# Scores moved to PSUM banks of their own and ahead of the turned keys, own-token Grams moved behind, activation tables loaded by hand, in a hybrid RWKV-7 and gated-linear-attention step

## The chip, the cores and the metric

The kernel runs on all 8 cores of one Trainium2 chip. The metric is the device time of the slowest core in microseconds (us). A core has TensorE (PE in the profile, its weight loads PEld), VectorE (DVE), ScalarE (ACT), GpSimd (POOL) and SyncE (SP), which here only issues DMAs. Each engine works through its own instructions in order, and the engines meet at semaphores. PSUM is eight banks, `bank0` to `bank7`.

## The reference

One layer of a decoder step with two token mixers side by side, and an FFN behind them:

```python
proj = xn @ w_in                                  # xn = RMSNorm(h)
# RWKV-7, 16 heads of 64: per token, state S (value x key)
sa = S @ (-kk_t)
S  = S * w_t + outer(sa, kk_t * a_t) + outer(v_t, k_t)
o_t = S @ r_t
# gated linear attention, 4 heads: S = diag(alpha_t) S + outer(k_t, v_t); o_t = q_t S
h = h + (sigmoid(gA) * rwkv + sigmoid(gB) * gla) @ w_o
h = h + (silu(xn2 @ w_gate) * (xn2 @ w_up)) @ w_down   # xn2 = RMSNorm(h)
y = RMSNorm(h)
```

There are 1024 prompt tokens (D_MODEL 1024, one sequence) and 8 sample tokens, each of these with states of its own. All is float32.

## The kernel before

**Split of the work.** Core c computes the states over the whole prompt up to its own 128 tokens (its copy of the prompt is padded in front), and outputs for those 128 tokens and one sample token. After an input norm and the low-rank inputs come four heads of gated linear attention (loop over `h`, code names with `g_`), then eight pairs of RWKV heads (loop over `i`, pair 0 to pair 7), then `w_o`, the FFN and the final norm.

**A pair.** The recurrence is solved in 16 chunks of 64 tokens. For each chunk the within-chunk dependence is a strictly lower 64x64 matrix (`gram` of BE and AR0, masked into `GL`), whose inverse is wanted. Its 16x16 diagonal blocks are inverted on VectorE in another layout (`block_inverses`), and the data goes there and back through DRAM: `relay` on SP writes GL out, reads the blocks into `GB_`, waits for the inverses (`blocks_ready`), writes them out and reads them back as `BI` (semaphore `relay_c`). VectorE then spreads BI into `X_` (`x_dense`) and GpSimd into its transpose `Y` (`y_dense`). Two levels of block elimination follow (`LEVELS`), and then the chunk maps U, H, M, N (`AFTER`). The sixteen chunks are then chained in `chunk_step`, one small product and one VectorE update each, while the projections of the next pair (`projection`, the list `PRODUCTS`, sorted into slots) run in between.

**What stands between Gram and inverse.** In `chunk_products(i)` TensorE does, while the relay is away: turning (transposing) the values, queries and keys by tokens (`values_turned`, `queries_turned`, `keys_turned`), the Grams of the own tokens (`own_grams`), the mean sum of the pair before, the gate's projection G, the variance sum of the pair before, the score product KE with AR0 (`scores`, masked by VectorE into `AK0`), AK0 with the values (`solved`, copied by ScalarE to `RH`), and then 16 steps of the next pair's key projection (`keys`, three 128x342 products each) into banks 0 and 1, the bonus sum, and two steps more (`KEYS_FIRST`). The scores and the solved values use banks 0 and 1, which the turned values, mean and variance use as well.

**Order.** It is written out by hand on every engine. On VectorE the masks of the scores stand behind `block_inverses(i)`, the spreading of X behind the bonus product. ScalarE's activation tables are loaded by automatic instructions (ACT_TABLE_LOAD) put ahead of each function that is not in the set last loaded: Ln and the Exp behind it load one each.

## Time and profile before

| | |
|---|---|
| time before | 1187.76 us, median of 2 runs (1184.57 to 1190.96) |
| the profiled execution's own time | 1189.94 us |
| its span, slowest core (core 1) | 1187.9 us (cores: 1175.0 to 1187.9) |
| TensorE busy | 1025.1 us, 86% |
| VectorE busy | 463.9 us, 39% |
| ScalarE busy | 353.9 us, 30% |
| GpSimd busy | 134.8 us, 11% |
| chain that ended last | PE 66%, DVE 14%, DMA 9%, ACT 5%, issue 3%, SP's queue 2% |
| granted TensorE clock, core 1 | 0.910 of full speed, mean |

The span runs from the first to the last instruction of the core; the execution's time lies 2 us above it. The chain that ended last is followed back from the last instruction, at each step to what released it. "PEclk" in a row is the granted clock as a share of full speed: 1.00 is 2.4 GHz and 0.50 is 1.2 GHz. In time, the gated heads take the stretch from 80 to 323 us, the eight pairs from 320 to 1023 us (82 to 86 us each in the middle), the output part the rest.

### The profile page before, as it was taken

Reading aid. Unit: us, or ns where it says so; the run is one execution under the profiler, and the core shown is the slowest. Engines: PE = TensorE matmul, PEld = TensorE weight load, DVE = VectorE, ACT = ScalarE, POOL = GpSimd, SP = SyncE. Lnnn points to the kernel's source line nnn. Section 1 sums busy time; section 2 is a strip of 40 time slices with the busy share of each in tenths; the row PEclk is TensorE's granted clock in tenths of the full one; section 3 lists DMA queues with packets and bytes.
Section 4 is the critical chain, followed back from the end, with each engine's and each line's share of the span. In section 5 each row is a group of like instructions: output and inputs, shape, how many; then the busy total and the mean of one; then the engine's idle time right before and its main releaser. Section 6 shows DMA issues by size and latency. Waiting matters only on the chain.

```text
span 1187.9 us, 27278 instructions; the slowest of 8 cores (1175.0 to 1187.9 us)
## 1 busy us (share of the span) xinstructions
PE 1025.1 (86%) x12400; PEld 897.9 (76%) x12400; DVE 463.9 (39%) x1044; ACT 353.9 (30%) x577; POOL 134.8 (11%) x84
## 2 busy tenths in 40 slices
PE   5589999999787997997988979979979967689996
PEld 3479696969667967877777769769678756589996
DVE  0631606060434454544544463554544543210001
ACT  5332424242242143251340441440431420120001
POOL 0000000000221022031031121211220200000000
PEclk9599898989897998998998999989989877599998
DMA  8040302030113012031121111130120045269841
GB/s 241 4 158 1 115 7 92 29 102 1 52 56 59 3 58 58 3 80 38 41 41 38 57 34 29 57 60 3 57 59 3 11 126 191 51 193 332 286 156 59
DMA packets 73619, 90.22 MB, mean 76 GB/s; under 512 B 54160, under 2 KB 56416, under 8 KB 71328
## 3 DMA queue, kind: packets, MB, share of 16 engines
q1 hardware_dynamic: 72416, 85.84, 24.7%
q0 software_dynamic: 1088, 2.64, 0.8%
q8 instruction: 98, 1.61, 0.6%
q14 instruction: 17, 0.14, 0.0%
HBM read 80.06 MB, written 8.40 MB: 74 GB/s over the span
## 4 chain that ended last, share of the span: by engine, by line
PE 66%; DVE 14%; DMA 9%; ACT 5%; issue 3%; SPq 2%; DVEq 0%; ACTq 0%
PE bank L562 66%; ACT phase L1010 3%; DMA gram_relay<-phase 3%; DMA kept<-in_w_gu 2%; DMA phase<-gram_relay 2%; DVE phase L1406 1%; ACT L1010 1%; DVE x_low L1295 1%; DVE phase L1509 1%; DVE phase L1298 1%; DVE phase L1473 1%; DVE phase L1470 1%; DMA phase<-in_w_glo 1%; DVE phase L1478 1%; DVE phase L1474 1%
## 5 line engine op out<-in xcount | busy, mean ns | idle before, releaser
L562 PE MATMUL bank<-phase,kept 64*64 64x64 f32 (+2 forms) x2368 | 217.2, 280 | 69.2 <-DVE kept L1514 41.4
L562 PE MATMUL bank<-phase 64*64 64x64 f32 (+3 forms) x4504 | 226.0, 237 | 41.8 <-DVE phase L1426 14.2
L562 PEld LDWEIGHTS bank<-phase 64*64 64x64 f32 (+3 forms) x4504 | 179.7, 143 | 94.8 <-issue 49.0
L562 PEld LDWEIGHTS bank<-phase,kept 64*64 64x64 f32 (+1 forms) x2368 | 189.5, 184 | 80.5 <-DVE kept L1514 42.5
L562 PE MATMUL bank<-kept 128*128 128x129 f32 (+5 forms) x816 | 159.7, 333 | 8.4 <-DVE kept L1458 4.2
L562 PEld LDWEIGHTS bank<-kept 128*128 128x128 f32 (+3 forms) x816 | 109.1, 191 | 48.1 <-issue 29.0
L562 PE MATMUL bank<-x_high,wk_high 128*128 128x342 f32 x312 | 109.9, 352 | 24.0 <-DVE x_low L1295 21.3
L1010 ACT ACTIVATE phase<-bank,kept 128x342 f32<-128x342 f32 (+2 forms) x120 | 63.1, 537 | 155.4 <-PE bank L562 152.4
L562 PE MATMUL bank<-x_low,wk_high 128*128 128x342 f32 x312 | 103.8, 333 | 0.0
L562 PE MATMUL bank<-x_high,wk_low 128*128 128x342 f32 x312 | 103.0, 330 | 0.0
L1010 ACT ACTIVATE phase<-phase 128x1025 f32<-128x1025 f32 (+4 forms) x93 | 77.2, 836 | 71.8 <-DVE phase L1618 39.0
L562 PE MATMUL bank<-kept,phase 64*64 64x64 f32 (+2 forms) x2072 | 91.2, 227 | 4.4 <-DVE kept L1540 4.0
L562 PEld LDWEIGHTS bank<-kept,phase 64*64 64x64 f32 (+2 forms) x2072 | 83.6, 142 | 8.9 <-DVE kept L1540 5.7
L562 PEld LDWEIGHTS bank<-x_high,wk_high 128*128 128x128 f32 x312 | 62.1, 199 | 31.5 <-issue 14.1
L562 PE MATMUL bank<-x_high,wv_high 128*128 128x342 f32 x216 | 79.4, 367 | 0.0
L1010 ACT ACTIVATE phase<-bank 128x512 f32<-128x512 f32 (+1 forms) x102 | 46.0, 478 | 110.8 <-PE bank L562 100.8
L1010 ACT ACT_TABLE_LOAD x56 | 71.8, 1283 | 18.5 <-DVE phase L1401 17.0
L562 PE MATMUL bank<-wv_high,x_high 128*128 128x256 f32 x256 | 72.5, 283 | 3.5 <-ACT phase L1077 3.3
L562 PE MATMUL bank<-wv_high,x_low 128*128 128x256 f32 x256 | 71.9, 281 | 0.0
L562 PE MATMUL bank<-wv_low,x_high 128*128 128x256 f32 x256 | 71.6, 280 | 0.0
L562 PE MATMUL bank<-x_low,wv_high 128*128 128x342 f32 x216 | 70.3, 325 | 0.0
L562 PE MATMUL bank<-x_high,wv_low 128*128 128x342 f32 x216 | 69.7, 323 | 0.0
(150 smaller groups left out, 1201.7 us busy)
## 6 DMA issues: line engine op xcount, KB each, us to landing
kept<-in_w_gu SPq DMA_DIRECT2D x44, 512.0 KB, 20.1
kept<-in_w_pair SPq DMA_DIRECT2D x32, 512.0 KB, 4.9
kept<-in_w_d SPq DMA_DIRECT2D x8, 1408.0 KB, 10.4
kept<-in_w_gla SPq DMA_DIRECT2D x8, 1024.0 KB, 5.2
phase<-in_xT SPq DMA_DIRECT2D x8, 513.0 KB, 9.8
kept<-in_w_gla SPq DMA_DIRECT2D x8, 512.0 KB, 5.8
gram_relay<-phase SPq DMA_DIRECT2D x16, 256.0 KB, 3.9
kept<-in_w_o SPq DMA_DIRECT2D x8, 512.0 KB, 11.2
```

Source lines behind the costliest of these rows:

```text
L562: return nc.tensor.matmul(out, lhsT, rhs, start=start, stop=stop)
L1010: return nc.scalar.activation(out, in_, func, bias=bias, scale=scale)
L1295: V_.tensor_tensor(XL[:, kt, :], XR[:, kt, :], XH[:, kt, :].bitcast(F32), ALU.subtract).then_inc(x_lo, 1)
L1298: V_.scalar_tensor_tensor(XR[:, kt, 0:TS], XR[:, kt, 0:TS], GAINS[:, 0, kt:kt + 1], N_RS, ALU.mult, ALU.mult).then_inc(xn_ready, 1)
L1406: V_.tensor_tensor_scan(B, CON[:, C_RR:C_RR + T], B, 0.0, ALU.mult, ALU.add).then_inc(ldr, 1)
L1470: step(V_.tensor_tensor(tmp, GB8[:, :, k, k + 1:8].unsqueeze(3).to_broadcast([P, 2, n, k]), X8[:, :, k, 0:k].unsqueeze(2).to_broadcast([P, ...
L1473: step(V_.tensor_tensor(below, below, tmp, ALU.subtract))
L1474: step(V_.tensor_tensor(tmp3, L21.unsqueeze(2).to_broadcast([P, 8, 8, 8]), XI[:, 0:8, 0, 0:8].rearrange("p k b -> p b k").unsqueeze(1).to_ ...
L1478: step(V_.tensor_tensor(tmp3, XI[:, 8:16, 0, 8:16].unsqueeze(2).to_broadcast([P, 8, 8, 8]), PW.rearrange("p k b -> p b k").unsqueeze(1).to ...
L1509: V_.tensor_tensor(GL[:, cs, :], by_chunks(3 + hf), over(CON[:, C_MG:C_MG + CR], 8), ALU.mult).then_inc(gram_ready, 1)
```

## The change

It does four things. Names in the order rows below: L562 (L569 after) is the helper `mm`; L791, L799, L823 (L798, L808, L831 after) are the turnings of values, queries and keys; `64x64` products with `phase,kept` in them are scores or solved values, `128x129` ones head sums or G, and `x_high,wk_high` the next pair's keys.

1. Scores and solved values get banks 5 and 6 and semaphores of their own (`scores_done`, `scores_ready`, `solved_done`, `solved_ready`). The scores run behind the first turned queries, their masks on VectorE ahead of the block inverses, the solved values behind the mean sum. The turned queries use banks 7 and 3, the turned keys 4, 7, 3 and 4.
2. The own tokens' Grams move behind the first eight steps of the next pair's keys, into banks 7 and 3; their masks on VectorE move behind the block inverses.
3. ScalarE's tables are loaded by hand (`tables`): set 6 holds both Ln and Exp, set 0 Exp and Tanh, set 18 Silu. This leaves 31 table loads where there were 56.
4. The eight input-load semaphores serve the weight units of the output part as well.

```diff
-TOKENS_BANK = (3, 4, 6, 5)
+QUERIES_BANK = (7, 3)
+TOKENS_BANK = (4, 7, 3, 4)
+SCORES_BANK = (5, 6)
+OWN_GRAM_BANK = (7, 3)
...
                 def scores():
-                    for b in range(2):
-                        pe.wait_ge(out_of[b], JOB[b, ("KA", i)] - 1)
-                    for b, last in enumerate(gram((0, 1), KE)):
-                        last.then_inc(done[b], 1)
+                    pe.wait_ge(ke_ready, i + 1)
+                    for last in gram(SCORES_BANK, KE):
+                        last.then_inc(scores_done, 1)
...
                 values_turned(0)
                 queries_turned(0)
+                scores()
                 queries_turned(1)
                 values_turned(1)
-                own_grams()
                 keys_turned(0)
+                pe.wait_ge(pw["G"], i * 16 + 16)
+                for kt in range(KT):
+                    own(("G", i), kt, W_G)
                 keys_turned(1)
                 if i:
                     head_sums(("mean", i - 1), O)
-                pe.wait_ge(pw["G"], i * 16 + 16)
-                for kt in range(KT):
-                    own(("G", i), kt, W_G)
+                pe.wait_ge(out_of[1], JOB[1, ("VT", i)])
+                solved(0)
+                solved(1)
                 keys_turned(2)
                 keys_turned(3)
                 if i:
                     pe.wait_ge(var_sq, i)
                     head_sums(("var", i - 1), OS)
-                scores()
-                solved(0)
-                solved(1)
-                keys(range(2 * KT))
+                keys(range(KT))
+                own_grams()
+                keys(range(KT, 2 * KT))
...
+            def tables(which):
+                nc.scalar.add_instruction(mybir.InstLoadActFuncSet(
+                    name=nc.get_next_instruction_name(), act_func_set_id=which, ins=[], outs=[]))
...
                     f(A, A, ACT.Copy, bias=1.0).then_inc(rate_ready, 1)
+                    tables(LN_EXP)
...
+                tables(EXP_TANH)
                 for vt in range(VT):
                     act.wait_ge(done[2], JOB[2, ("g gate", h, vt)])
                     f(TGB[:, vt, :], bank[2][:, 0:NO], ACT.Tanh, scale=0.5).then_inc(out_of[2], 1)
+                tables(LN_EXP)
                 act.wait_ge(g_ops, h + 1)
```

The turned queries had banks 5 and 6 before (`bank[5 + hf]` in `queries_turned`). `KT` is 8.

**TensorE, pair 3, from the values on.** Before:

```order
L791 MATMUL bank<-kept,phase 128x128 [waits bank1_evacuated,bank0_evacuated]
L791 MATMUL bank<-kept,phase 128x128 x3
L799 MATMUL bank<-kept,phase 128x128 x8
L791 MATMUL bank<-kept,phase 128x128 [waits bank2_evacuated]
L791 MATMUL bank<-kept,phase 128x128 x3
L562 MATMUL bank<-phase 64x64 [waits query_transposes_ready,gram_keys_ready]
L562 MATMUL bank<-phase 64x64 x3
L562 MATMUL bank<-phase,kept 64x64 x4
```

After:

```order
L798 MATMUL bank<-kept,phase 128x128 [waits bank1_evacuated,bank0_evacuated]
L798 MATMUL bank<-kept,phase 128x128 x3
L808 MATMUL bank<-kept,phase 128x128 x4
L569 MATMUL bank<-phase,kept 64x64 [waits gram_keys_ready]
L569 MATMUL bank<-phase,kept 64x64 x31
L808 MATMUL bank<-kept,phase 128x128 [waits gram_ready]
L808 MATMUL bank<-kept,phase 128x128 x3
L798 MATMUL bank<-kept,phase 128x128 [waits bank2_evacuated]
L798 MATMUL bank<-kept,phase 128x128 x3
L831 MATMUL bank<-kept 128x128 [waits gram_ready]
```

The 32 score products now stand between the two halves of the turned queries and wait for nothing that comes later than the Gram's mask; the own tokens' Grams are gone from here.

**TensorE, pair 3, up to the next pair's first key step.** Before:

```order
L823 MATMUL bank<-kept,phase 128x128 [waits query_transposes_ready]
L823 MATMUL bank<-kept,phase 128x128 x3
L823 MATMUL bank<-kept,phase 128x128 [waits own_gram_ready]
L823 MATMUL bank<-kept,phase 128x128 x3
L562 MATMUL bank<-kept 128x129 [waits bank1_evacuated,centred_square_ready]
L562 MATMUL bank<-phase,kept 64x64 [waits bank1_evacuated,bank0_evacuated]
L562 MATMUL bank<-phase,kept 64x64 x31
L562 MATMUL bank<-phase,kept 64x64 [waits bank0_evacuated]
L562 MATMUL bank<-phase,kept 64x64 x15
L562 MATMUL bank<-phase,kept 64x64 [waits bank1_evacuated]
L562 MATMUL bank<-phase,kept 64x64 x15
L562 MATMUL bank<-x_high,wk_high 128x342 [waits bank0_evacuated,pair_weights_low_ready]
```

After:

```order
L569 MATMUL bank<-kept 128x129 [waits bank1_evacuated]
L569 MATMUL bank<-phase,kept 64x64 [waits scores_ready,bank0_evacuated,bank1_evacuated]
L569 MATMUL bank<-phase,kept 64x64 x15
L569 MATMUL bank<-phase,kept 64x64 [waits scores_ready,bank1_evacuated]
L569 MATMUL bank<-phase,kept 64x64 x15
L831 MATMUL bank<-kept,phase 128x128 [waits query_transposes_ready]
L831 MATMUL bank<-kept,phase 128x128 x3
L831 MATMUL bank<-kept,phase 128x128 [waits transposes_ready]
L831 MATMUL bank<-kept,phase 128x128 x3
L569 MATMUL bank<-kept 128x129 [waits bank1_evacuated,centred_square_ready]
L569 MATMUL bank<-x_high,wk_high 128x342 [waits bank0_evacuated,pair_weights_low_ready]
```

The scores and solved values stood last ahead of the keys, with a wait for VectorE's masks between them; now the solved values are ahead of the last two turned keys and the keys follow the variance sum.

**ScalarE, pair 1, between the rates and the keys' norm.** `kept<-bank,kept 128x131` is T0R, the receptance's half of the mix, which VectorE waits for. Before:

```order
L1010 ACTIVATE phase<-bank,kept 128x341 [waits bank2_done]
L1010 ACTIVATE phase<-phase 128x1025 [waits bank2_evacuated,bank1_evacuated,bank0_evacuated]
L1010 ACTIVATE kept<-bank,kept 128x131 [waits receptance_done]
L1010 ACT_TABLE_LOAD [waits bank2_evacuated,bank1_evacuated]
L1010 ACTIVATE phase<-phase 128x1025 [waits bank0_evacuated]
L1010 ACT_TABLE_LOAD
L1010 ACTIVATE phase<-phase 128x1025 [waits k_square_logs_ready]
```

After:

```order
L1021 ACTIVATE phase<-bank,kept 128x341 [waits bank2_done]
L1021 ACTIVATE phase<-phase 128x1025 [waits bank2_evacuated,bank1_evacuated,bank0_evacuated]
L1017 ACT_TABLE_LOAD
L1021 ACTIVATE kept<-bank,kept 128x131 [waits receptance_done]
L1021 ACTIVATE phase<-phase 128x1025 [waits bank2_evacuated,bank1_evacuated,bank0_evacuated]
L1021 ACTIVATE phase<-phase 128x1025 [waits k_square_logs_ready]
```

One load instead of two, and it stands ahead of T0R where both stood behind it.

## Rows read from the trace of the kernel before

**Rows 1.** the page's groups: executions, busy us, mean ns, idle before

```profile
L1010 ACT ACT_TABLE_LOAD x56 | 71.8, 1283 | 18.5 <-DVE phase L1401 17.0
```

**Rows 2.** chain of waits, pair 3: start us, us, what

```profile
627.79 0.61 DVE kept L1514
628.45 12.46 PE bank L562 x114
...
640.93 0.30 DVE kept L1538
```

**Rows 3.** VectorE in order of time, pairs 0, 6, 7: X spread from the relay

```profile
389.63 1.21 DVE L1540 TENSOR_TENSOR kept<-phase,kept 128x1024 f32<-128x1024 f32 x1
...
889.87 1.22 DVE L1540 TENSOR_TENSOR kept<-phase,kept 128x1024 f32<-128x1024 f32 x1
...
971.16 1.23 DVE L1540 TENSOR_TENSOR kept<-phase,kept 128x1024 f32<-128x1024 f32 x1 [2.35 <-DMA phase<-inverse_relay]
```

**Rows 4.** GpSimd in order of time, pairs 0, 3, 6, 7: Y spread from the relay

```profile
383.67 1.89 POOL L537 TENSOR_TENSOR phase<-phase,kept 128x1024 f32<-128x1024 f32 x1 [13.34 <-DMA phase<-inverse_relay]
...
634.74 1.89 POOL L537 TENSOR_TENSOR phase<-phase,kept 128x1024 f32<-128x1024 f32 x1 [14.67 <-DMA phase<-inverse_relay]
...
882.76 1.89 POOL L537 TENSOR_TENSOR phase<-phase,kept 128x1024 f32<-128x1024 f32 x1 [14.51 <-DMA phase<-inverse_relay]
...
971.22 2.92 POOL L537 TENSOR_TENSOR phase<-phase,kept 128x1024 f32<-128x1024 f32 x1 [28.60 <-DMA phase<-inverse_relay]
```

**Rows 5.** TensorE in order of time, pair 3: turned keys' end, first next keys

```profile
620.20 0.39 PE L562 MATMUL bank<-kept 128*128 128x129 f32 x2
...
632.05 0.65 PE L562 MATMUL bank<-x_high,wk_high 128*128 128x342 f32 x1
```

**Rows 6.** TensorE in order of time: 64 products with X, pairs 2 and 7

```profile
563.91 2.08 PE L562 MATMUL bank<-kept,phase 64*64 64x64 f32 x64
...
972.44 3.68 PE L562 MATMUL bank<-kept,phase 64*64 64x64 f32 x64 [3.96 <-DVE kept L1540]
```

**Rows 7.** stretches of one us: engines' busy us, then PEclk, DMA share, GB/s

```profile
371.00:372.00 1.00, 0.50 (x36) 0.36 (x27) 0.84 (x5) 0.10 (x1) 0.00 (x0) 1.00 0.00 0
374.00:375.00 1.00, 0.00 (x0) 0.00 (x0) 0.93 (x3) 0.00 (x0) 0.00 (x0) 0.65 0.00 0
...
1003.00:1004.00 1.00, 1.00 (x31) 1.00 (x29) 0.00 (x0) 0.00 (x0) 0.00 (x0) 0.50 0.00 0
```

**Rows 8.** VectorE in order of time, pairs 3 and 7: last N product taken

```profile
665.16 0.69 DVE L1574 TENSOR_TENSOR phase<-bank,phase 128x512 f32<-128x512 f32 x1 [1.05 <-PE bank L562]
...
1007.28 0.69 DVE L1574 TENSOR_TENSOR phase<-bank,phase 128x512 f32<-128x512 f32 x1 [2.42 <-PE bank L562]
```

**Rows 9.** VectorE in order of time, pair 4, where the receptance is mixed

```profile
678.38 0.35 DVE L1392 SCALAR_TENSOR_TENSOR kept<-bank,kept 128x128 f32<-128x128 f32 x1 [0.64 <-ACT kept L1010]
```

**Rows 10.** chain of waits, pair 4, after it

```profile
679.52 11.55 PE bank L562 x99
```

**Rows 11.** chain of waits, first table load on it

```profile
26.41 1.28 ACT L1010
```

**Rows 12.** ScalarE in order of time: gated attention's first head, kernel's end

```profile
128.50 0.28 ACT L1010 ACTIVATE phase<-bank 128x129 f32<-128x129 f32 x1 [3.44 <-PE bank L562]
129.39 0.37 ACT L1099 COPY phase<-bank 128x256 f32<-128x256 f32 x1 [0.61 <-PE bank L562]
...
1177.52 1.28 ACT L1010 ACT_TABLE_LOAD   x1
1178.81 0.31 ACT L1010 ACTIVATE phase<-phase 128x129 f32<-128x129 f32 x1
```

**Rows 13.** GpSimd in order of time, pair 0: low half of the keys' weights

```profile
367.98 2.35 POOL L500 TENSOR_TENSOR wk_low<-kept,wk_high 128x1024 fp32r<-128x1024 f32 x1 [14.72 <-ACT wk_high L1017]
```

**Rows 14.** VectorE in order of time, pairs 0 and 3: inverses' first step

```profile
369.85 0.72 DVE L1465 TENSOR_TENSOR phase<-kept,phase 128x128 f32<-128x128 f32 x1 [2.56 <-DMA phase<-gram_relay]
...
620.83 0.37 DVE L1465 TENSOR_TENSOR phase<-kept,phase 128x128 f32<-128x128 f32 x1 [2.72 <-DMA phase<-gram_relay]
```

More of the change, by code:

```diff
@@ L18 @@
 AX = mybir.AxisListType
+EXP_TANH, LN_EXP, SILU = 0, 6, 18
 CORES = 8
@@ L89, in job_list @@
             jobs += [(("mean", i - 1), (1,)), (("var", i - 1), (1,))]
-        jobs += [(("KA", i), (0, 1)), (("RH", i), (0, 1)), (("G", i), ONE), (("bonus", i), ONE)]
+        jobs += [(("G", i), ONE), (("bonus", i), ONE)]
     return jobs + [(("mean", NP - 1), (1,)), (("var", NP - 1), (1,))]
@@ L307, in hybrid_step @@
         RS = at(take(NO), NO)
-        x_loaded = [sem(f"x{kt}_loaded") for kt in range(KT)]
+        slot_loaded = [sem(f"slot{j}_loaded") for j in range(NU)]
+        x_loaded, u_loaded = slot_loaded[0:KT], slot_loaded
         ones_loaded, con_loaded, par_loaded = sem("ones_loaded"), sem("con_loaded"), sem("par_loaded")
@@ L364, in hybrid_step @@
         h_loaded = sem("h_loaded")
-        u_loaded = [sem(f"unit{j}_loaded") for j in range(NU)]
         d_loaded = [sem(f"down{j}_loaded") for j in range(ND)]
@@ L1094, in _ @@
                     pair_high(0, "V")
+                tables(EXP_TANH)
                 for vt in range(VT):
@@ L1097, in _ @@
                     f(TGB[:, vt, :], bank[2][:, 0:NO], ACT.Tanh, scale=0.5).then_inc(out_of[2], 1)
+                tables(LN_EXP)
                 act.wait_ge(g_ops, h + 1)
@@ L1141, in first_phase @@
                     f(A, A, ACT.Copy, bias=1.0).then_inc(rate_ready, 1)
+                    tables(LN_EXP)
                 if s == ENDS["W", 2] + 5:
@@ L1200, in second_phase @@
                     norm_square(i - 1)
+                for b in range(2):
+                    act.wait_ge(solved_done, i * 2 + b + 1)
+                    nc.scalar.copy(RH[:, 8 * b:8 * b + 8, :].rearrange("p c t -> p (c t)"), bank[SCORES_BANK[b]][:, :]
+                                   ).then_inc(solved_ready, 1)
                 keys_by_tokens(2)
+                keys_by_tokens(3)
                 if i:
                     norm_root(i - 1)
-                keys_by_tokens(3)
-                for b in range(2):
-                    act.wait_ge(done[b], JOB[b, ("RH", i)])
-                    nc.scalar.copy(RH[:, 8 * b:8 * b + 8, :].rearrange("p c t -> p (c t)"), bank[b][:, :]
-                                   ).then_inc(out_of[b], 1)
+                tables(EXP_TANH)
                 if i:
@@ L1223, in second_phase @@
                         mix(i + 1, "K", b, P_MUK)
+            tables(EXP_TANH)
             act.wait_ge(p_start, 1)
@@ L1233, in _ @@
                     second_phase(i)
+            tables(LN_EXP)
             norm_square(NP - 1)
@@ L1247, in _ @@
             inverse_rms(0)
+            tables(SILU)
             for ft in range(FT):
@@ L1250, in _ @@
                 f(HID[:, ft, :], bank[(KT + 2 * ft) % NB][:, 0:NO], ACT.Silu).then_inc(silu_ready, 1)
+            tables(LN_EXP)
             for m in range(KT):
@@ L1510, in second_phase @@
                                      ).then_inc(gram_ready, 1)
-                def scores(b):
-                    cs = slice(8 * b, 8 * b + 8)
-                    dve.wait_ge(done[b], JOB[b, ("KA", i)])
-                    V_.tensor_tensor(AK0[:, cs, :], by_chunks(b), over(CON[:, C_MK:C_MK + CR], 8), ALU.mult
-                                     ).then_inc(out_of[b], 1)
                 if i:
@@ L1520, in second_phase @@
                 first_phase(i, SLOTS + 1)
+                for b in range(2):
+                    cs = slice(8 * b, 8 * b + 8)
+                    dve.wait_ge(scores_done, i * 2 + b + 1)
+                    V_.tensor_tensor(AK0[:, cs, :], by_chunks(SCORES_BANK[b]), over(CON[:, C_MK:C_MK + CR], 8), ALU.mult
+                                     ).then_inc(scores_ready, 1)
                 dve.wait_ge(out_of[2], JOB[2, ("V", i)])
                 V_.tensor_scalar(VD, IDS, V[:, T:TS], None, ALU.mult).then_inc(smp_in, 1)
+                if i:
+                    centre(i - 1)
+                block_inverses(i)
                 dve.wait_ge(own_gram, i + 1)
@@ L1525, in second_phase @@
                 for e in range(2):
-                    last = V_.tensor_tensor(OG_[:, :, e, :], bank[OWN_BANK[e]][:, 0:2 * CR]
+                    last = V_.tensor_tensor(OG_[:, :, e, :], bank[OWN_GRAM_BANK[e]][:, 0:2 * CR]
                                             .rearrange("p (g t) -> p g t", t=CR), own_masks, ALU.mult)
                 last.then_inc(own_taken, 1)
-                if i:
-                    centre(i - 1)
-                block_inverses(i)
-                scores(0)
-                scores(1)
                 if i:
```

47 lines of the change are left out of this document (24 added, 23 removed).

## The prediction

> **What bounds the kernel now.** I read the page's shares first: TensorE is busy 86% of the span, so the question is where it stands still or does work that something waits for. The chain of waits answers that for a pair. In pair 3 the block inverses end at 627.79 us; the chain then goes not to the relay but to the score mask on VectorE, 12.46 us of TensorE (solved values, sixteen key steps, bonus sum), and the bonus product at 640.93 [rows 2]. Only behind that does VectorE spread X. The relay's data were there long before: GpSimd, which waits for the same data and for nothing else, starts on Y at 634.74 [rows 4]. The same distance shows in pairs 0 to 6: X is started at 389.63 against Y at 383.67 in the first of them, 889.87 against 882.76 in the last [rows 3, 4]. The seven distances are 5.96, 5.78, 5.76, 6.40, 6.12, 4.76 and 7.11 us, 41.9 together; only in pair 7, which has no keys of a next pair, both start on the relay (971.16 and 971.22). So each pair has a queue on TensorE that outlasts the relay, after TensorE had stood still waiting for the inverses: turned keys and variance sum end by 621, the first key step comes at 632.05 [rows 5].
>
> The second cost is on ScalarE: 56 table loads of 1283 ns [rows 1]. Eleven of them lie on the chain, from 26.41 us to 1177.52 [rows 11, 12]: two in the input norm, one in gated head 0, two in pair 0's key norm, and two each in the last pair's norm, the FFN's norm and the final norm.
>
> **The change part by part.**
>
> *Keys before the relay's return: 41.9 us less.* Without the score mask behind the inverses, TensorE needs no VectorE result between the turned keys and key step 8. The block inverses' end stays where it is, and X starts when the relay lands, as Y does. For this the keys and the bonus must be done by then. From the turned keys' end, 620.2 plus 0.4 [rows 5], the scores and solved values that come before them add about 1.2 and 2.1 us at full clock (for the second see [rows 6]), and the own Grams 0.5 less: keys start at about 623.2. Before, 48 key products took from 632.05 to 640.7, of which 1.6 us at half clock; at full clock that is about 7.6 us. Keys, own Grams and two last steps end near 632.7, bonus included; its input is ready at 630.2, 2.4 us behind the inverses. The relay lands at 634.74 and X is spread 1.2 us later, at 635.95. TensorE thus waits about 3.3 us, where before VectorE waited 10: the cover suffices by that much, and if it is gone each us costs a us. The waits that are next: the relay itself, which nothing here shortens, and Y, which GpSimd takes 2.92 us for when VectorE spreads X at the same time, as pair 7 shows, against 1.89 alone [rows 4]. TensorE asks for Y only behind 64 products with X and a key step, 2.6 us and the 1.2 us of the spreading; so it is not late.
>
> *Masks of the scores on VectorE* fall into its wait for the relay's first return and cost nothing as long as the mean sum is there by 620.8. By my count it is there at 620.1, which is close; the cost if it is not is a few tenths per pair, and I take 0.
>
> *GpSimd over the inverses: 2.1 us more.* On ScalarE the high half of the keys' weights moves behind one turned-keys copy and the later turned queries, some 1.3 us. GpSimd's low half then overlaps the inverses' start. Pair 0 shows that overlap: GpSimd from 367.98 for 2.35 us, the first step 0.72 us against 0.37 in pair 3 [rows 13, 14]. Six pairs by 0.35. Bounds: 0 and twice that.
>
> *Tables taken off the chain: 11 x 1.283 = 14.1 us less.* After a dropped load the next function starts where the load did: at the end the Exp starts 0.01 us behind the load [rows 12]. The Trainium skill, "ScalarE: Activation LUTs", section "What ACT_TABLE_LOAD costs", counts a drain on top, 2.66 us for each switch; by that the eleven would give 29.3 us and the forecast would be 15 us lower, but the row shows no such gap behind the load.
>
> *The new load ahead of T0R: 7.7 us more.* In pairs 0, 1, 2, 4, 5 and 6 VectorE waits for T0R on the chain (0.64 us in pair 4 at 678.38 [rows 9]), and behind it TensorE runs 11.55 us without a pause into the next Gram [rows 10]. A load ahead of T0R shifts all of it by 1.28. The loads that it replaces stood behind T0R, off the chain but for pair 0. In pairs 3 and 7 T0R was early and nothing is lost. Bounds: 0 and 8 x 1.28 = 10.3.
>
> *Loads in the gated heads: 3.3 us more.* The load behind the second gate Tanh starts at 128.78 and ends at 130.06; the copy behind it began at 129.39, on the chain [rows 12]. That is 0.69 in each of four heads, and the load ahead of the first Tanh ends some 0.18 late in three. The two loads saved at each head's end were hidden.
>
> *The new gap and the clock: 4.8 us more.* No row shows this gap. In pair 0 the clock fell at about 374.3 when TensorE had been still since 371.5 [rows 7], 2.8 us. The new gap is 3 to 4 us, so a fall is possible in each pair. Its price: 64 products with X take 3.68 us at half clock, 2.08 at full [rows 6], so 1.6, and at most as much again for the next 64, before it rises. I take 2.4 us in two pairs; bounds 0 and 7 x 3.2 = 22.4.
>
> Semaphores shared with the weight units cost nothing: they were waited for once each, at the start.
>
> Sum: 41.9 + 14.1 - 2.1 - 7.7 - 3.3 - 4.8 = 38.1. From the profiled execution's own 1189.94 us, 1151.8 us; the median of the runs lies 0.2% lower, so **1150 us**, 3.2% faster.
>
> **The rivals.** *The clock falls in every new gap.* For it: the gap is longer than the 2.8 us of rows 7. Against it: TensorE is dense before and behind. Price 12 to 17.6 us beyond the sum: 1162 to 1168.
>
> *The keys run at half clock.* Where the clock falls around the inverses, as before, the 48 key products take up to 7 us longer, which uses the 3.3 us and 3 to 4 more of each pair's 6: half of the 41.9 is lost, 1170. Against it: TensorE no longer stands still before the keys.
>
> *The order does not bind as I read it:* X's spreading stays late behind the bonus, whose input comes behind inverses, own masks and merge. Then the first term is zero and the tables nearly cancel their costs: 1187.
>
> *Slower: the clock stays down through the block elimination.* At 1003 us it is at 0.50 with TensorE busy all of the time [rows 7]. In pair 7 the stretch from X to the last N product lasts from 971.16 to 1007.28, in pair 3 from 640.93 to 665.16 [rows 2, 3, 8]: 36.1 against 24.2 us. With 11.9 us in each of seven pairs, 83 us, in place of the 4.8, the time is 1228. The change is slower than before once the clock costs over 6.1 us a pair (38.1 and 4.8 over seven), by over 2% from 9.5 us on. Against it: pair 7 lacks the key products that keep TensorE occupied.
>
> **How the numbers follow.** The forecast, 1138 to 1161, has 0.74; the clock in every gap 0.14, keys at half clock 0.06, the unbound order 0.03, slower 0.03. Low end 1136: no falls (4.8), no T0R cost (7.7), 2 us of the others. High end 1170 takes in both clock cases. Beyond lie some 12%. A measurement here tells about 2% from no change, that is 1164: faster 0.74 + two thirds of 0.14 + a little = 0.84; same 0.13; slower 0.03.
>
> **What would show it.** In the profile after: X and Y start together in all pairs; TensorE's key steps lie under the block inverses and a wait of 3 us stands ahead of the products with X; 31 table loads; VectorE's wait for T0R is about 1.9 us in five pairs; the output part is 7.7 us shorter. The forecast is wrong if block inverses start later than the relay's first return, if the granted clock is 0.50 where X is used, or if the bonus product still comes last.

## The result, and the profile after

The changed kernel takes 1175.7 us (median of 11 runs, 1172.53 to 1185.31) beside 1194.22 us of the kernel before in the same session (median of 10; the lowest is 1184.57). The ratio is **0.9877, 95% interval 0.9849 to 0.9905**: 1.2% faster, which is within the 2% that one measurement tells from no change, and outside the forecast range of 1136 to 1170. Its profiled execution took 1177.44 us, with a span of 1175.4. In a slower state of the chip some cores show a lower clock and the time is longer: ratios leave such runs out (here four of the ten before, 1215.6 us and above), and where a kernel below has no ratio, too few runs were free of it, and only stretches of its trace are compared.

The page of the kernel after, its busy shares and the granted clock in 40 slices, and the table loads from the list of its groups:

```profile
PE 1038.0 (88%) x12400; PEld 904.6 (77%) x12400; DVE 468.3 (40%) x1044; ACT 323.6 (28%) x552; POOL 141.7 (12%) x84
...
PEclk9599898989888999989988988999998887599999
...
L1017 ACT ACT_TABLE_LOAD x31 | 39.8, 1283 | 1.3 <-PEq L1731 0.8
```

25 of 56 loads [rows 1] are gone, yet TensorE is busy for 13 us longer (1025.1 us before), with the same 12400 matmuls. The work has not grown; it ran more slowly. Part of the chain of waits in pair 3 (start us, us, what), answering [rows 2], shows the change doing what it says and what came of it:

```profile
629.92 5.18 PE bank L569 x45
...
635.21 0.47 PE bank L569 x2
...
635.71 0.30 DVE kept L1558
...
636.06 1.21 PE bank L569 x6
637.27 3.75 issue
641.02 9.00 PE bank L569 x192
```

The bonus product (L1558) now comes 4 us ahead of X, and TensorE stands still for 3.75 us (2.64 to 4.82 us over the pairs and cores, 3.48 in the median). VectorE and GpSimd, in order of time, start X and Y together (before, they were 4.76 to 7.11 us apart in pairs 0 to 6 [rows 3, 4]):

```profile
639.70 1.23 DVE L1560 TENSOR_TENSOR kept<-phase,kept 128x1024 f32<-128x1024 f32 x1 [3.69 <-DMA phase<-inverse_relay]
```

```profile
639.74 2.93 POOL L544 TENSOR_TENSOR phase<-phase,kept 128x1024 f32<-128x1024 f32 x1 [14.39 <-DMA phase<-inverse_relay]
```

TensorE in order of time: the 64 products with X take 3.68 us, which before only pair 7 showed [rows 6].

```profile
641.02 3.68 PE L569 MATMUL bank<-kept,phase 64*64 64x64 f32 x64 [3.75 <-issue]
```

Stretches of two us (engines' busy us, then PEclk, DMA share, GB/s), answering [rows 7]: the clock is at its lower level, 1.2 GHz or 0.50, from just before 640 us, inside the gap that ends at 641.02; and a second time from about 677 us, behind a short stop of TensorE for VectorE's result.

```profile
638.00:640.00 2.00, 0.00 (x0) 0.00 (x0) 0.30 (x1) 0.00 (x0) 0.26 (x1) 0.95 0.78 249
640.00:642.00 2.00, 0.98 (x18) 1.01 (x20) 0.92 (x1) 0.00 (x0) 2.00 (x1) 0.50 0.02 6
...
646.00:648.00 2.00, 2.00 (x63) 2.00 (x62) 0.00 (x0) 0.00 (x0) 0.00 (x0) 0.85 0.00 0
674.00:676.00 2.00, 1.50 (x6) 0.59 (x4) 1.93 (x4) 1.16 (x2) 0.00 (x0) 1.00 0.00 0
676.00:678.00 2.00, 1.62 (x12) 0.83 (x12) 0.61 (x3) 1.93 (x3) 0.00 (x0) 0.83 0.60 129
678.00:680.00 2.00, 2.00 (x9) 0.93 (x10) 0.70 (x2) 1.90 (x2) 0.76 (x1) 0.50 0.97 391
```

That stop, in TensorE's rows in order of time, is where a chunk step waits for VectorE, which is busy with the decay scan and the steps queued behind it:

```profile
676.38 0.33 PE L569 MATMUL bank<-phase 64*64 64x64 f32 x4 [0.88 <-DVE phase L1449]
```

**Where the time went.** Five VectorE instructions cut each pair into stretches: AR1, the first step of the block inverses, the copy that ends the block inverses, the spreading of X, and the first addition of the own products (L1600). I took their starts on all eight cores, for each core the sum over pairs 0 to 6, and then the median of the cores. A "fall" is a place where the granted clock, read in slices of one us, drops below 1; 7 pairs on 8 cores make 56 chances.

| us in seven pairs | before | after |
|---|---|---|
| AR1 to the inverses' start | 78.6 | 78.6 |
| block inverses | 46.4 | 51.6 |
| inverses' end to X | 92.5 | 49.9 |
| X to own addition | 175.8 | 188.4 |
| own addition to next AR1 | 190.6 | 203.1 |
| falls between AR1 and inverses' end | 56 | 0 |
| falls between inverses' end and own addition | 0 | 56 |
| falls between own addition and next AR1 | 12 | 51 |
| us at the lower clock from AR1 to X, mean of the cores | 57.9 | 5.9 |
| us at the lower clock from X to next AR1, mean of the cores | 10.2 | 69.1 |

The third line is the gain, 42.6 us. The others give back 30.3: inverses 5.2, X to own 12.6, own to AR1 12.5. Outside the pairs, as means over eight cores: up to the first AR1 358.5 us before and 361.3 after (single cores scatter from 355.9 to 361.1, and from 357.5 to 365.2); last pair 60.7 and 59.6; from its own addition to the end 178.7 and 172.6. Mean span 1183.2 and 1166.0, so 17.2 us in place of 38.1.

So the low clock has grown little, from 68.1 to 75.0 us in seven pairs; it has moved. Before, it lay around the inverses, where TensorE waited for much of the time; this is pair 3 of the kernel before, 4.72 us busy in 11 us:

```profile
621.00:632.00 11.00, 4.72 (x128) 4.55 (x128) 9.09 (x26) 3.90 (x6) 0.00 (x0) 0.77 0.08 26
```

After, it lies where the chain of waits runs through TensorE. The falls from own addition to next AR1 have two places in the main: behind the stop at the scan (45 of the 51; all 12 before) and behind TensorE's later wait for T0R (4); two begin earlier, 3 us behind the own addition.

### The profile page after: what moved, and what is told of

Same layout as the page of the kernel before. It is cut to its first block, busy times and chain, and to the rows that moved or that the text cites. A ratio compares the mean times of both kernels' runs of the same rounds, so it can differ in the third digit from the quotient of the medians.

```text
span 1175.4 us, 27213 instructions; the slowest of 8 cores (1157.5 to 1175.4 us)
## 1 busy us (share of the span) xinstructions
PE 1038.0 (88%) x12400; PEld 904.6 (77%) x12400; DVE 468.3 (40%) x1044; ACT 323.6 (28%) x552; POOL 141.7 (12%) x84
## 3 DMA queue, kind: packets, MB, share of 16 engines
q0 software_dynamic: 1088, 2.64, 0.8%
## 4 chain that ended last, share of the span: by engine, by line
PE 77%; DVE 9%; issue 6%; ACT 5%; DMA 2%; SPq 1%; DVEq 0%; ACTq 0%
PE bank L569 74%; ACT phase L1021 2%; PE bank L831 1%; ACT L1017 1%; DMA phase<-in_w_glo 1%; DVE x_low L1318 1%; DVE phase L1321 1%; ACT wv_high L1028 1%; SPq L401 1%; PE bank L808 1%; DVE phase L1429 1%; DVE phase L1449 1%; PE bank L798 1%; DVE phase L1594 0%; DMA gram_relay<-phase 0%
## 5 line engine op out<-in xcount | busy, mean ns | idle before, releaser
L569 PE MATMUL bank<-phase 64*64 64x64 f32 (+3 forms) x4504 | 228.9, 238 | 42.2 <-DVE phase L1449 13.9
L569 PEld LDWEIGHTS bank<-phase 64*64 64x64 f32 (+3 forms) x4504 | 182.2, 144 | 100.3 <-issue 56.8
L569 PE MATMUL bank<-phase,kept 64*64 64x64 f32 (+2 forms) x2368 | 211.4, 264 | 14.2 <-ACT phase L1021 11.2
L569 PEld LDWEIGHTS bank<-phase,kept 64*64 64x64 f32 (+1 forms) x2368 | 180.4, 168 | 25.0 <-DMA kept<-in_consts 7.1
L569 PE MATMUL bank<-kept 128*128 128x129 f32 (+5 forms) x816 | 164.6, 338 | 14.8 <-ACT phase L1021 8.4
L569 PEld LDWEIGHTS bank<-kept 128*128 128x128 f32 (+3 forms) x816 | 111.2, 193 | 56.5 <-issue 28.3
L569 PE MATMUL bank<-x_high,wk_high 128*128 128x342 f32 x312 | 110.3, 354 | 24.2 <-DVE x_low L1318 21.5
L569 PE MATMUL bank<-kept,phase 64*64 64x64 f32 (+2 forms) x2072 | 100.3, 243 | 31.2 <-issue 30.8
L569 PEld LDWEIGHTS bank<-kept,phase 64*64 64x64 f32 (+2 forms) x2072 | 92.6, 157 | 35.9 <-issue 34.3
L569 PE MATMUL bank<-x_low,wk_high 128*128 128x342 f32 x312 | 103.8, 333 | 0.0
L569 PE MATMUL bank<-x_high,wk_low 128*128 128x342 f32 x312 | 103.5, 332 | 0.0
L569 PEld LDWEIGHTS bank<-x_high,wk_high 128*128 128x128 f32 x312 | 62.0, 199 | 31.7 <-issue 14.3
L569 PE MATMUL bank<-x_high,wv_high 128*128 128x342 f32 x216 | 81.0, 375 | 0.0
L569 PE MATMUL bank<-wv_high,x_high 128*128 128x256 f32 x256 | 73.2, 286 | 2.2 <-ACT phase L1092 2.1
L569 PE MATMUL bank<-wv_high,x_low 128*128 128x256 f32 x256 | 72.6, 284 | 0.0
L569 PE MATMUL bank<-wv_low,x_high 128*128 128x256 f32 x256 | 72.3, 283 | 0.0
L569 PE MATMUL bank<-x_low,wv_high 128*128 128x342 f32 x216 | 71.1, 329 | 0.0
L569 PE MATMUL bank<-x_high,wv_low 128*128 128x342 f32 x216 | 70.6, 327 | 0.0
L1449 DVE SCALAR_TENSOR_TENSOR phase<-bank,phase 128x64 f32<-128x64 f32 x128 | 36.0, 282 | 79.8 <-PE bank L569 78.8
```

Source lines behind the costliest of these rows:

```text
L569: return nc.tensor.matmul(out, lhsT, rhs, start=start, stop=stop)
L1449: V_.scalar_tensor_tensor(SS[(c + 1) % 2], bank[3][:, 0:HD], DC[:, c:c + 1], NS[:, c, :], ALU.mult, ALU.add).then_inc(s_ready, 1)
```

## The experiments

**Fill the gap ahead of X.** Idle products keep TensorE at work where it now waits; `CON` holds constants, bank 6 has been read by then, and `FILL` is 4.

```
                 keys(KEYS_FIRST)
+                if i + 1 < NP:
+                    pe.wait_ge(solved_ready, i * 2 + 2)
+                    for _ in range(FILL):
+                        mm(bank[6][:, 0:512], CON[:, C_BONES:C_BONES + P],
+                           CON[:, C_RR:C_RR + 512], True, True)
```

> The kernel after, and in seven pairs four more products of TensorE, 128x512 each, into a bank that nobody reads, between the last key step and the wait for X (about 3.4 us of work in a gap of 3.75 us). They add work and compute nothing that is used. Theory 'clock': what the new gap costs is the clock that falls in it; with it filled, the distance from X's spreading to the own product's addition goes back from 26.7 to about 25.1 us, at most 12 us in seven pairs; against the kernel before 0.977 instead of 0.988. Rival 'GpSimd': Y's spreading (2.93 us beside VectorE) is what makes the stretch longer; then the distance stays at 26.7 and the time at 0.988. Second rival: the filling outlasts the relay and the time is longer than after's.

Measured: **0.9758 [0.9719, 0.9797]**, 1161.05 us. TensorE in order of time, pair 3 (a product of 512 columns shows as two MATMULs, so the four are x8):

```profile
622.02 3.59 PE L570 MATMUL bank<-kept 128*128 128x512 f32 x8
625.55 2.08 PE L570 MATMUL bank<-kept,phase 64*64 64x64 f32 x64
```

The products with X are back at 2.08 us, though GpSimd spreads Y beside VectorE as in after. X to own addition is 25.2 us (177.0 in seven pairs, 11.4 less than after), with 2 falls instead of 56. With 28 more products the kernel takes about 1.2% less than after. The GpSimd rival falls. Own addition to next AR1 stays at 201.8 us and 33 falls.

**The table load ahead of T0R, moved behind it.**

```
                     f(A, A, ACT.Copy, bias=1.0).then_inc(rate_ready, 1)
-                    tables(LN_EXP)
...
                         f(T0R, bank[6][:, 0:RC], ACT.Copy, ...).then_inc(mu_ready, 1)
+                        tables(LN_EXP)
```

> The kernel after, with the pair's load of the Ln and Exp tables moved behind the copy T0R (three slots later, still ahead of the Ln). Theory 'T0R alone': the distance from the own addition to the next AR1 shrinks from 29.4 by 1.0 to 1.28 us in the pairs in which VectorE waits for T0R, 5 to 8 us in all, 0.982 of the kernel before; the clock still falls behind the decay scan. Rival 'T0R brings the fall': the idle time that the load makes is what lets the clock fall there; the distance goes back to 26.8, 18 us less in all, 0.973. Rival 'clock hides it': as TensorE runs at half clock there anyway, nothing waits for T0R and the time stays at 0.988.

Measured: 0.9855 [0.9819, 0.9891], 1171.66 us; own addition to next AR1 203.6 us, 47 falls. No gain there: the third expectation. Chain of waits in pair 4:

```profile
672.58 0.20 DVE phase L1449
672.79 0.04 issue
672.83 18.27 PE bank L569 x126
```

T0R is off the chain, but TensorE runs for 18.27 us from the chunk step behind the scan into the next Gram, at the lower clock to begin with. Stretches without a fall take 26.8 us here and 28.2 in after; with a fall mostly 29.3 to 29.5 in both. So the load costs 1.4 us where the clock stays up, and nothing where it has fallen already.

**The order alone** (after with the compiler's own loads; every `tables(...)` line taken out).

> The kernel after with the compiler's own table loads instead of those by hand; the order and the banks are the changed ones. By the terms of the prediction: 14.1 us lost (eleven loads), 11 us gained (T0R 7.7, gated heads 3.3), so 3 us slower than after, 0.990 of the kernel before. If the load ahead of T0R also brings the clock's fall behind the scan, the gain is 16 us and it is as fast as after or 2 us faster, 0.986. The gap's fall (26.7 instead of 25.1 us) stays by either.

Measured: 0.9900 [0.9863, 0.9937], 1177.38 us, as the prediction's terms have it; but not by its terms throughout. First AR1 to last AR1 is 566.9 us (mean over cores) against 572.4 in after, and from the last pair's own addition to the end 178.4 against 172.6. X to own addition is 188.0: the gap's fall belongs to the order. Between own addition and next AR1 the clock falls 41 times of 56 (37 of them behind the scan), against 12 in the kernel before: most of that too comes with the order, without any load ahead of T0R.

**The loads by hand alone** (the kernel before, with the loads at the changed kernel's places).

> The kernel before with the loads by hand at the changed kernel's places; order and banks are those of before. By the terms of the prediction: 14.1 less, 7.7 and 3.3 more: 3 us faster, 0.997. If the load ahead of T0R brings a fall of the clock behind the scan in each pair: 12.6 instead of 7.7, 0.999 to 1.003. If the tables cost nothing there and the two-a-pair fall comes from the order alone: 0.991.

Measured: **1.0103 [1.0073, 1.0133]**, 1200.54 us: slower, outside all three expectations. Own addition to next AR1 takes 205.8 us against 190.6, 45 falls instead of 12; X to own addition stays at 175.9. Chain of waits, pair 4:

```profile
690.09 1.28 ACT L1012
...
691.39 0.38 ACT kept L1016
...
691.79 0.35 DVE kept L1410
...
692.26 0.42 DVE phase L1419
692.69 0.20 DVE phase L1444
...
692.93 12.96 PE bank L563 x100
```

The load is on the chain, as predicted; behind it TensorE needs 12.96 us for 100 products, where [rows 10] has 11.55 for 99. TensorE in order of time and stretches of one us around the wait for T0R say why:

```profile
692.93 0.37 PE L563 MATMUL bank<-phase 64*64 64x64 f32 x4 [1.70 <-DVE phase L1444]
```

```profile
692.00:693.00 1.00, 0.07 (x2) 0.07 (x4) 1.00 (x5) 0.00 (x0) 1.00 (x1) 1.00 0.51 209
693.00:694.00 1.00, 1.00 (x7) 0.90 (x8) 0.58 (x2) 0.59 (x1) 1.00 (x2) 0.55 0.01 4
```

The load makes TensorE's stop for T0R 1.70 us long, and the clock falls behind it: 34 of the 45 falls begin there, and 11 behind the scan, where the kernel before has 12. In the old order, then, the loads add the falls behind T0R and leave the scan's alone; the new order adds the scan's.

**Both falls of the second place taken apart.** The first edit puts one idle product where TensorE stops behind the scan; the second kernel has it and the load behind T0R.

```
                 for s in range(SLOTS):
+                    if s == 8 and i < NP:
+                        mm(bank[4][:, 0:512], CON[:, C_BONES:C_BONES + P],
+                           CON[:, C_RR:C_RR + 512], True, True)
                     if s % 2 == 0:
                         chunk_step(i - 1, s // 2)
```

> The kernel after and one idle product of 128x512 on TensorE ahead of the chunk step that waits behind the decay scan; nothing else. Theory 'the fall hides the load': no fall begins between own addition and next AR1, and the load ahead of T0R shows in all pairs: 26.8 + 0.25 (the product) + 1.4 = 28.4 to 28.5 us instead of 29.2 on average, 5 us less in all, 0.984 of the kernel before. Rival 'the load brings no cost at all': 27.07 us as with both edits, 15 us less, 0.976. The fall in the gap ahead of X stays: X to own addition 26.7 us.

> The same, with the Ln and Exp tables also loaded behind T0R. Theory: 27.07 us from own addition to next AR1 in all pairs, 1.4 us a pair and 10 us in all below the run with the product alone, 0.976 of the kernel before; X to own addition stays at 26.7. Rival: with the load gone and the gap's fall left, the clock falls behind the scan all the same in half of the pairs, 0.98.

Measured: scan_only **0.9921 [0.9892, 0.9949]**, no faster than after, with 210.9 us from own addition to next AR1 and 54 falls of 56; scan_t0r **0.9754 [0.9718, 0.9789]**, with 189.6 us (27.07 in a pair) and 0 falls of 56. X to own addition is alike in both, 187.3 and 187.6. scan_only on TensorE, VectorE and by stretches of one us, around T0R in pair 4:

```profile
675.09 0.33 PE L569 MATMUL bank<-phase 64*64 64x64 f32 x4 [1.94 <-DVE phase L1451]
```

```profile
673.95 0.35 DVE L1417 SCALAR_TENSOR_TENSOR kept<-bank,kept 128x128 f32<-128x128 f32 x1 [2.32 <-ACT kept L1023]
```

```profile
674.00:675.00 1.00, 0.00 (x0) 0.00 (x0) 1.00 (x5) 0.00 (x0) 1.00 (x1) 1.00 1.04 426
675.00:676.00 1.00, 0.91 (x8) 0.84 (x9) 0.74 (x3) 0.43 (x1) 1.00 (x1) 1.00 0.17 66
676.00:677.00 1.00, 1.00 (x9) 0.67 (x7) 0.00 (x0) 0.97 (x2) 1.00 (x2) 0.75 0.00 0
677.00:678.00 1.00, 1.00 (x4) 1.00 (x5) 0.28 (x1) 0.73 (x1) 1.00 (x1) 0.50 0.00 0
```

With the first stop filled, TensorE stops 1.94 us for T0R, and the clock falls behind that instead. Without the load the same stop is 0.52 us and nothing falls (scan_t0r, TensorE in order of time; then its chain, 11.54 us for 99 products as in [rows 10]):

```profile
669.26 0.33 PE L569 MATMUL bank<-phase 64*64 64x64 f32 x4 [0.52 <-DVE phase L1451]
```

```profile
669.26 11.54 PE bank L569 x99
```

My expectation of 28.4 us for scan_only counted the load's time and not its clock; it is 29.94, so the load costs 2.87 us a pair, 21 us in seven, wherever the scan's stop has not taken the clock first. Each of the two edits alone changes nothing that is clear of the intervals (0.9855 and 0.9921 beside 0.9877); together they give 0.9754.

**Gap filled and load moved; and with the scan's stop filled too.** These are the edits shown above, combined.

> The kernel after with both: the four idle products in the gap ahead of X, and the Ln and Exp tables loaded behind T0R. Moved alone, the load gained nothing that shows (own addition to next AR1 29.4 us), because the clock fell behind the scan in 47 of 56 stretches (7 pairs of 8 cores). Theory 'either the load or the fall': the load costs 1.4 us just where the clock stays up; with the gap filled that is so in about 30 of 56, so the stretch without a fall goes from 28.2 to 26.8 us and the time down by 1.4 x 7 x 0.55 = 5 us, 0.972 of the kernel before. Rival: the load is never on the path, 0.976 as with the gap filled alone. Second rival: without the load the fall comes more often, and it is 0.976 to 0.98.

> As the run before it in this list (gap filled, tables behind T0R), and one more idle product of 128x512 on TensorE ahead of the chunk step that waits behind the decay scan (0.88 us of stall there). Theory: the clock falls there because TensorE stands still for that long; with it filled no fall begins between own addition and next AR1, the stretch is 26.8 us in all pairs, 0.968 of the kernel before. Rival: the fall does not come from that stall but from the thin work around it; the stretch stays at 29.4 us in half of the pairs, and the product adds up to 0.9 us each, 0.974 to 0.978.

Measured by stretches: gap_t0r 177.7 us from X to own addition and 196.5 from there to AR1, 31 falls, and 26.81 us where none comes; scan_filled 179.0 and 192.4, or 177.4 and 189.5 with no fall on cores 0 to 3 alone, and 27.06 or 27.07 us in pairs 1 to 6. So filling the gap does not keep the clock up at the scan; filling the scan's stop does.

**Real work in the gap.**

```
-KEYS_FIRST = (16, 17)
-KEYS_AT = {0: (18,), 1: (), 2: (19,), 3: (), 4: (20,), 5: ()}
-KEYS_AFTER = (21, 22, 23)
+KEYS_FIRST = (16, 17, 18, 19, 20, 21, 22, 23)
+KEYS_AT = {0: (), 1: (), 2: (), 3: (), 4: (), 5: ()}
+KEYS_AFTER = ()
```

> The kernel after with real work in the gap in place of idle products: the six key steps that stood between and behind the products with X and Y (3 between, 3 behind) all come ahead of the wait for X, 18 products of 128x342, 2.9 us at full clock. Theory 'clock': the clock stays up there, as with the idle products, and the stretch from X to the own addition loses 1.6 us of clock and gains or loses what the six steps covered: if they covered waits for VectorE of 0.3 to 0.5 us each, nothing more is won, 0.976; if they lay on the path, 2.9 us a pair more, 0.96. Rival: the gap is shorter than they are in some pairs, and without them TensorE stands still in the elimination long enough for the clock to fall there, 0.985 or worse.

Measured by stretches: X to own addition 159.9 us (22.81 in a pair) against 188.4 in after and 175.8 before; 2 falls there. TensorE in order of time: 0.90 us are left of the gap here (0.6 in the median of pairs and cores), and X's products run at the upper clock, 2.4 GHz.

```profile
624.82 2.08 PE L569 MATMUL bank<-kept,phase 64*64 64x64 f32 x64 [0.90 <-issue]
626.84 3.95 PE L569 MATMUL bank<-phase 64*64 64x64 f32 x128
```

The six key steps lay on the path in the elimination: 2.4 us a pair come on top of the clock's 1.5. Between own addition and next AR1, where nothing was changed, the clock still falls 46 times.

**The keys' high half copied earlier on ScalarE.**

```
+                if i + 1 < NP:
+                    pair_high(i + 1, "K")
                 keys_by_tokens(0)
-                if i + 1 < NP:
-                    pair_high(i + 1, "K")
```

> The kernel after with the copy of the next keys' weights (high half) put back ahead of the first turned keys' copy on ScalarE. Theory 'GpSimd': its low half then ends before the block inverses; they take 6.6 instead of 7.3 us (8.5 in pair 0), up to 5 us in seven pairs, 0.984 to 0.985 of the kernel before. Rival: GpSimd starts later for another reason (its own queue), and the inverses stay at 7.3: 0.988. Second rival: the turned keys' copies come later and the solved values with them, the bonus gets behind the relay, and it is slower, 0.990.

Measured by stretches: block inverses 49.0 us instead of 51.6, half of what they had lost against the 46.4 before, other stretches about as in after (best_parts and keys_scan, below, differ by this edit and the heads' and have 48.8 and 51.7). GpSimd and VectorE of after in order of time, pair 1: the low half runs until 461.1, and the inverses' first step takes 1.03 us until it is over, then the steps of 0.18 go on; in pair 0 it takes 2.12 ([rows 13, 14] show 0.72 there, and 0.37 alone).

```profile
458.76 2.35 POOL L507 TENSOR_TENSOR wk_low<-kept,wk_high 128x1024 fp32r<-128x1024 f32 x1 [11.11 <-ACT wk_high L1028]
```

```profile
376.97 2.12 DVE L1488 TENSOR_TENSOR phase<-kept,phase 128x128 f32<-128x128 f32 x1 [2.17 <-DMA phase<-gram_relay]
...
460.31 1.03 DVE L1488 TENSOR_TENSOR phase<-kept,phase 128x128 f32<-128x128 f32 x1 [0.46 <-DMA phase<-gram_relay]
```

That agrees with the Trainium skill, "GPSIMD Engine Reference", section "1. Specifications": GpSimd's way to SBUF is shared with VectorE, with contention for VectorE instructions that have two inputs in SBUF, as this step has.

**The gated heads' loads inside ScalarE's waits.**

```
+                tables(EXP_TANH)
                 for q in range(2):
                     act.wait_ge(g_kt, h * 2 + q + 1)
...
-                tables(EXP_TANH)
                 for vt in range(VT):
...
-                tables(LN_EXP)
                 act.wait_ge(g_ops, h + 1)
...
                 nc.scalar.copy(GKS[0:1, :], ...).then_inc(g_ksm, 1)
+                tables(LN_EXP)
```

> The kernel after, only the two table loads of each gated head moved: the Exp and Tanh set ahead of the wait for the turned keys, the Ln and Exp set behind the copy of the key sums. From the last turned-keys copy to the first copy behind the gate's Tanh it is 9.95 us in the kernel after and 9.06 in the one before. Theory: this distance is 8.7 to 9.1 us in all four heads, 3.5 us less in all; 0.985 of the kernel before. Rival: TensorE's gate products then end last and nothing is won, 0.988.

Measured: 0.9849 [0.9815, 0.9882], 1168.71 us. ScalarE in order of time, of after and of this kernel, head 0:

```profile
122.79 0.58 ACT L1104 COPY phase<-bank 128x512 f32<-128x512 f32 x1 [2.20 <-PE bank L662]
...
131.44 1.28 ACT L1017 ACT_TABLE_LOAD   x1
132.74 0.37 ACT L1116 COPY phase<-bank 128x256 f32<-128x256 f32 x1
```

```profile
120.58 0.59 ACT L1105 COPY phase<-bank 128x512 f32<-128x512 f32 x1 [2.20 <-PE bank L662]
...
129.65 0.37 ACT L1115 COPY phase<-bank 128x256 f32<-128x256 f32 x1 [0.61 <-PE bank L569]
...
130.23 1.28 ACT L1017 ACT_TABLE_LOAD   x1
```

9.95 us in after, 9.07 here, 9.06 in the kernel before. The first AR1 comes at 355.3 us on average, 6 us ahead of after's; 3.5 of them are this distance in four heads. Counted from the cast of the weights `in_w_glo`, whose transfer lands between 22 and 29 us from core to core, to the first AR1 it is 5.4: 335.1 us in after and 329.7 here, means of the cores. Between head 0's copy and that AR1 the clock is at its lower level for 45.6 us in after and for 37.6 here, as in the kernel before.

**What the experiments point to.** Five edits together: real work in the gap, load behind T0R, scan's stop filled, high half earlier, heads' loads hidden.

> The kernel after with five edits: the six late key steps ahead of the wait for X, the Ln and Exp tables behind T0R, one idle product ahead of the chunk step behind the scan, the keys' high half ahead of the first turned keys' copy, and both table loads of a gated head inside ScalarE's waits. From the stretches of the runs so far, in seven pairs: X to own addition 22.8 instead of 26.7 us (27), own addition to next AR1 27.1 instead of 29.4 (16), inverses 7.0 instead of 7.35 (2.5), heads 3.5: 49 us below after, 0.947 of the kernel before. Rival: with the stretches shorter the clock falls in new places, 0.955 to 0.965.

> As the run before it, without the edits of the gated heads and without the earlier copy of the keys' high half. If the parts add up, 6 us slower than it, 0.952 of the kernel before; if those two are worth nothing, the same.

Measured: best_parts **0.9463 [0.9433, 0.9493]**, 1123.32 us beside 1187.84; keys_scan 0.9538 [0.9506, 0.9571], 1133.14. The parts add up. In best_parts the inverses' end to X takes 49.9 us, X to own addition 160.1 and own addition to next AR1 189.7, with 1 fall in the gap and 3 between own addition and AR1, none of them behind the scan. Its page: busy shares, and the granted clock.

```profile
PE 1006.0 (90%) x12414; PEld 882.2 (79%) x12414; DVE 468.6 (42%) x1044; ACT 321.8 (29%) x552; POOL 142.8 (13%) x84
...
PEclk9599898998899999989999999999999975699998
```

TensorE is busy for 32 us less than in after. What is left at the lower clock is the head and the last pair, and I tried the latter:

```
                 def keys(ms):
                     for m in ms:
                         if i + 1 < NP:
                             projection(i + 1, m)
+                        else:
+                            mm(bank[0][:, 0:288], CON[:, C_BONES:C_BONES + P],
+                               CON[:, C_RR:C_RR + 288], True, True)
```

> The first kernel of this list with 24 idle products (128x288) of TensorE in the last pair where the other pairs have their key steps. They compute nothing. It tests the last pair: there the products with X and Y run at half clock. Theory: the clock stays up, and from X's spreading to the own addition it is 23 to 26 us instead of 32 to 36, 8 to 10 us less, 0.939 of the kernel before. Rival: the clock falls there all the same, behind the idle products; 0.947.

Measured: 0.9476 [0.9447, 0.9505], no gain on best_parts. X to own addition in pair 7 is 33.7 us against 34.0. In five-us stretches of one core the clock is at 0.50 and TensorE busy for little more than half of the time, waiting for results of the elimination between products; idle work ahead of it does not help there.

```profile
950.00:955.00 5.00, 2.68 (x28) 1.84 (x28) 2.34 (x9) 0.00 (x0) 0.00 (x0) 0.50 0.00 0
955.00:960.00 5.00, 2.71 (x24) 1.58 (x24) 1.70 (x6) 0.00 (x0) 0.00 (x0) 0.50 0.00 0
```

## Why the prediction was wrong

*Keys before the relay's return, 41.9 us:* right. 42.6 measured, X and Y start together, and TensorE waits 3.75 us (3.3 forecast).

*Masks of the scores, 0:* right; AR1 to the inverses' start is 78.6 us in both. The rival "the keys run at half clock" did not come: no fall begins between AR1 and the inverses' end, where one began in all 56 stretches before.

*GpSimd over the inverses, 2.1 us:* right mechanism, too small, 5.2 measured. I took the extra from the one pair that showed the overlap before (0.35); with the low half starting nearer to the inverses they take 0.2 to 1.7 us more in a pair. Starting it earlier gave half of it back.

*Tables off the chain, 14.1 us:* right in the main. At the end, where six of the eleven lie, it is 6.1 us less (7.7 forecast), and still 5.8 between order_only and after. At the head the transfer of `in_w_glo`, which a cast waits for, scatters (23.0 to 26.1 us before, 22.8 to 29.1 after, and as widely in tables_only), so I count from the cast on, as means of the cores: to head 0's copy it is 105.5 us before and 102.3 after, 3.2 less, where three loads saved and head 0's own give 3.0. The two loads of pair 0's key norm do not show: from head 0's copy to AR1 it takes 228.2 us before and 228.2 in heads_hidden, which has this saving and the load ahead of T0R. By the Trainium skill's 2.66 us for a switch ("ScalarE: Activation LUTs", "What ACT_TABLE_LOAD costs") the end would have shrunk by an estimated 16 us; the trace, with 6.1, does not agree.

*The load ahead of T0R, 7.7 us:* this step failed too. The load does stand on the chain, but its price was wrong in both directions: 0 where the clock has fallen behind the scan, 1.4 where it stays up, and 2.87 where TensorE's longer stop takes the clock itself. The stretch it belongs to costs 12.5 us.

*Loads in the gated heads, 3.3 us:* right mechanism, too small; 0.89 in each of four on ScalarE's rows, but 5.4 in all by heads_hidden, with 8 us more at the lower clock. No step priced that clock. The first AR1 is 2.8 us later on average, where five loads saved, the heads' four and pair 0's load ahead of T0R made it 1.8 us earlier by my terms.

*The new gap and the clock, 4.8 us:* this step failed. "I take 2.4 us in two pairs": the clock fell in all seven pairs on all eight cores, for 12.6 us; a granted clock of 0.50 where X is used was among the prediction's own signs of being wrong. The rival "the clock falls in every new gap" came true, though its price for that was too high (16.8 to 22.4 us in all), and even so it ended at 1168, for want of the second place: no step looked at the stop behind the decay scan, which was there before (12 falls of 56, 2.6 us each) and takes the clock in 45 of 56 now. The two stretches of a pair together, 25.1 us where I had 11.2 (the 4.8 and five of the six loads ahead of T0R; the sixth is pair 0's, at the head), the inverses' 3.1 and the head's 4.6, less 0.7 from the first term, make up the 21 us between the forecast gain and the measured one.

The argument against the rival was that TensorE is dense on both sides of the gap. The trace of before had the counter-evidence: TensorE was dense until 371.5 us, stopped, and had its clock lowered 2.8 us later [rows 7]. A gap that is expected to be longer than one seen to drop the clock has to be priced with a fall each time.

**Open:** why the clock falls behind the scan in 37 of 56 cases with the order alone (45 in after) and in 12 with the old one (11 in tables_only), although the stop is the same 0.9 us. The fall in the gap ahead of it is not all of it: with the gap filled, gap_filled, gap_t0r and keys_in_gap still show it 27, 31 and 29 times. Before, TensorE was also idle ahead of the keys (6.3 of 11 us in pair 3), and its clock fell there in each pair; whether that spared the clock later was not tried.

## What to carry to other kernels

Moving work out of a stretch that waits leaves a hole on the engine that did the work; price the hole with a fall of the clock, and look for real work to put in it, which paid twice here, 1.5 us a pair for the clock and 2.4 for the work itself. Count the falls by place, also those that an edit takes away: one that lies where TensorE waits anyway costs little. When two stops follow each other, each can take the clock, so test them together: two edits that were worth 0.2 and -0.4% singly, neither clear of noise, gave 1.2% as a pair. Table loads by hand belong where ScalarE is seen to wait; count what stands behind each on the chain, since the same loads made the kernel before 1.0% slower.

## What the runs showed of the hardware

Idle products make a kernel faster: 28 that nobody reads took about 1.2% off. A stop of 0.88 us was followed by a lower clock in 45 of 56 cases in after and in 12 in the kernel before; none of 56 came in scan_t0r, where the stop for T0R is 0.52 us, and 2 of 56 in keys_in_gap, where the stop ahead of X is 0.6 us in the median. The stretch from own addition to next AR1 took the same 29.4 us with the load ahead of T0R and without it, where the clock had fallen behind the scan (after and t0r_first): at 1.2 GHz TensorE was so slow there that the late input was hidden.
